# Semaphores cleared by ranges, and the second phase's sample in four groups of 32 partitions

**Profile.** One profiled execution on the slowest core, in us unless ns is written; L12 is line 12 of the kernel. 1 busy time (PEld: TensorE's weight loads), 2 busy tenths in 40 slices (PEclk: granted clock), 3 DMA queues, 4 the chain that ended last, 5 costly groups with the idle time before them and its releaser, 6 DMA issues. The chain is left out here.

```text
span 1787.1 us, 39439 instructions; the slowest of 8 cores (1764.6 to 1787.1 us)
## 1 busy us (share of the span) xinstructions
PE 1477.1 (83%) x16320; PEld 1064.9 (60%) x16320; DVE 1095.2 (61%) x1987; ACT 773.6 (43%) x1369; POOL 423.2 (24%) x317
## 2 busy tenths in 40 slices
PE   3898998999949769999999999988774699589587
PEld 2566666656525457777777777777663455266344
DVE  4887777877657356666666666666646442245442
ACT  4555566544444134444444544443332322244431
POOL 0212221210116243333333333322320122100011
PEclk7999999999969869999999999999887799689789
DMA  6253343367573232322222223223451810450350
GB/s 162 105 188 127 141 143 131 137 185 249 192 226 135 91 100 80 90 73 73 73 79 80 84 75 95 61 73 96 127 174 56 255 64 20 129 182 15 117 170 26
DMA packets 136682, 208.94 MB, mean 117 GB/s; under 512 B 57948, under 2 KB 61676, under 8 KB 136504
## 3 DMA queue, kind: packets, MB, share of 16 engines
q1 hardware_dynamic: 136504, 206.41, 36.9%
HBM read 146.10 MB, written 60.28 MB: 115 GB/s over the span
## 5 line engine op out<-in xcount | busy, mean ns | idle before, releaser
L1738 ACT CAST a_tu<-a_pm 128x512 f16<-128x512 f32 x192 | 113.3, 590 | 229.7 <-PE a_pu L1424 229.2
L619 POOL TENSOR_TENSOR a_rn<-a_ss,a_minus_half 128x8 f32<-128x8 f32 x34 | 82.8, 2436 | 397.1 <-DVE a_ss L693 397.1
L789 PE MATMUL a_pk<-a_wk,a_mix_high 128*128 128x512 f32 x272 | 149.6, 550 | 22.7 <-DVE a_wk_low L829 19.2
L1944 DVE TENSOR_TENSOR a_sc<-a_psc,masks 128x512 f32<-128x512 f32 x128 | 82.5, 686 | 114.7 <-PE a_psc L1382 96.3
L1868 POOL TENSOR_TENSOR a_sc<-a_sc,masks 128x512 f32<-128x512 f32 x64 | 93.5, 1462 | 240.2 <-DVE a_sc L1944 240.2
L1422 PE MATMUL a_pm<-a_tu,a_mp 128*128 128x64 f16 x1536 | 120.1, 195 | 29.3 <-DVE a_mp L1984 29.3
L1984 DVE TENSOR_TENSOR a_mp<-a_pm,masks 128x512 f16<-128x512 f32 x192 | 124.5, 681 | 24.9 <-PE a_pm L1412 24.7
L1422 PEld LDWEIGHTS a_pm<-a_tu,a_mp 128*128 128x128 f16 x1536 | 101.1, 99 | 58.0 <-DVE a_mp L1984 41.5
L1424 PE MATMUL a_pu<-a_mp,a_tu 128*128 128x64 f16 x1536 | 119.0, 195 | 0.0
L1738 ACT CAST a_tu<-a_pu 128x512 f16<-128x512 f32 x192 | 114.7, 598 | 0.0
L790 PE MATMUL a_pk<-a_wk,a_mix_low 128*128 128x512 f32 x272 | 108.1, 397 | 0.0
(11 more groups left out here) (502 smaller groups left out, 4139.7 us busy)
## 6 DMA issues: line engine op xcount, KB each, us to landing
factors<-a_stage SPq DMA_DIRECT2D x110, 256.0 KB, 2.4
a_wr<-in_a_w_in SPq DMA_DIRECT2D x8, 2048.0 KB, 9.2
a_xs<-in_x_tiles SPq DMA_DIRECT2D x21, 516.0 KB, 4.0
tok_b<-a_bh SPq DMA_DIRECT2D x34, 256.0 KB, 2.5
tok_k<-a_kh SPq DMA_DIRECT2D x34, 256.0 KB, 4.2
a_fac_a<-factors SPq DMA_DIRECT2D x16, 512.0 KB, 4.1
a_fac_t<-factors SPq DMA_DIRECT2D x16, 512.0 KB, 4.3
a_fac_k<-factors SPq DMA_DIRECT2D x16, 512.0 KB, 5.4
```

The costliest lines, as they stand in the source:

```text
L619: nc.gpsimd.tensor_tensor(rn[:, :], ss[:, :], minus_half[:, :].to_broadcast([P, HH]), ALU.pow).then_inc(rn_ready, 1)
L789: nc.tensor.matmul(out, high[:, j, :], w_high[:, j, cols], start=(j == 0), stop=False)
L1738: last = nc.scalar.copy(half_cols(tu[t % 2][:, group[g], i, :], b, i), src)
L1944: nc.vector.tensor_tensor(sc[:, 0:2 + t % 2:1 + t % 2, 4 * q + e:4 * q + 4:2, :], psc[e][:, :].rearrange("p (i n c) -> p n i c", i=2, n=2) ...
```

**Timings so far.**

| | us |
|---|---|
| median of three runs (lowest, highest) | 1784.64 (1783.02, 1789.71) |
| the profiled execution | 1788.81 |
| its span on the slowest core, number 7 | 1787.1 |
| spans of the eight cores | 1764.6 to 1787.1 |
| busy: PE, DVE, ACT, POOL | 1477.1, 1095.2, 773.6, 423.2 |
| semaphore clears (count): POOL, ACT, DVE, PE | 116, 115, 114, 113 |
| second phase: release of its block to release of the next | 499.2 to 620.7 |

**Reference program.**

```python
def _rwkv7_mixer(x, shift0, wkv0, mu, w_in, ...):
    xprev = jnp.concatenate([shift0[:, None, :], x[:, :-1]], axis=1)
    dx = xprev - x
    xr, xw, xk, xv, xa, xg = (x + dx * mu[j] for j in range(6))
    ...
    v = xv @ w_in[2]
    gate = jax.nn.silu(xg @ w_in[3])
    ...                      # scan over the tokens gives o
    o = normalized(o) * gn_g + gn_b
    bonus = (jnp.sum(r_h * k_h * r_k, -1, keepdims=True) * v_h)
    out = ((o + bonus) * gate) @ w_out
```

**Modification.** There are two edits. In `clear_semaphores` the semaphores' numbers are gathered into runs of neighbours, and ScalarE alone clears each run with one instruction. In `phase_a2` the loop over tiles is one shorter, and the sample gets buffers, loads, products and stores of its own, in the layout of the later phases: 32 token columns (16 real) against 256 channels in each of four groups, the full fp32 values against the rounded weight and their bf16 copies against the weight's remainder. Its mixing stands on GpSimd, its two products on TensorE in the second half of the first tile.

```diff
--- before.py
+++ after.py
@@ -179,28 +179,16 @@
 
 def clear_semaphores(nc, sems):
 
+    numbers = sorted(s.num for s in sems)
+    starts = [n for n in numbers if n - 1 not in numbers]
+    ends = [n + 1 for n in numbers if n + 1 not in numbers]
     block = nc.Block()
     with block:
 
-        @block.gpsimd
-        def _(pool):
-            for s in sems[0::4]:
-                pool.sem_clear(s)
-
         @block.scalar
         def _(act):
-            for s in sems[1::4]:
-                act.sem_clear(s)
-
-        @block.vector
-        def _(dve):
-            for s in sems[2::4]:
-                dve.sem_clear(s)
-
-        @block.tensor
-        def _(pe):
-            for s in sems[3::4]:
-                pe.sem_clear(s)
+            for first, end in zip(starts, ends):
+                act.sem_clear(range(first, end))
 
 
 def gemm(nc, out, xT, w, cols):
@@ -863,8 +851,19 @@
         v = [sb(f"v{i}", [P, D]) for i in range(2)]
         g, gmul, gadd, piece = (sb(n, [P, D]) for n in ("g", "gmul", "gadd", "piece"))
 
...
+        s_out = tuple(bank("s_out" + k)[:, 0:QUARTER] for k in "vg")
...
@@ -876,7 +875,7 @@
         v_stored = [sem(f"v_stored{i}") for i in range(2)]
         gmul_stored, gadd_stored = sem("gmul_stored"), sem("gadd_stored")
 
-        TILES = T + 1 - PRE
+        TILES = T - PRE
         halves = [slice(h * HALF, (h + 1) * HALF) for h in range(2)]
         blocks = lambda w: w.rearrange("(j p) n -> p j n", p=P)
         cuts = WeightCuts(nc, sem, [(blocks(io["a_w_in"][0, i]), w, w_low, halves[h]) for h in range(2)
@@ -900,10 +899,25 @@
             load_x(0)
             cuts.load(sp, 0)
             load_x(1)
+            sp.dma_start(s_x[:, :, :], io["x_tiles"][T, :, :, 0:LANES + 1]).then_inc(s_x_loaded, 16)
             for i in range(1, 4):
                 cuts.load(sp, i)
             for i, name in enumerate(("a_gn_g", "a_gn_b")):
                 sp.dma_start(par[:, i, :], io[name].to_broadcast([P, D])).then_inc(par_loaded, 16)
+            for i, name in enumerate(("a_gn_g", "a_gn_b")):
+                for k in range(GROUPS):
+                    sp.dma_start(s_par[lanes(k), i, :], io[name][:, channels_of(k)].to_broadcast([LANES, QUARTER])).then_inc(s_par_loaded, 16)
+            sp.wait_ge(s_zeroed, 1)
+            for k in range(GROUPS):
+                heads = slice(k * NH // GROUPS, (k + 1) * NH // GROUPS)
+                sp.dma_start(s_bonus[tokens_of(k), :], io["bonus"][T * P:T * P + DSEQ, heads]).then_inc(s_bonus_loaded, 16)
+
+            def s_store():
+                for src, name, ready, value in ((s_v, "tok_v", s_v_ready, 1), (s_gadd, "gate_add", s_gadd_ready, 1), (s_g, "gate_mul", s_gmul_ready, 1)):
+                    sp.wait_ge(ready, value)
+                    for k in range(GROUPS):
+                        sp.dma_start(io[name][(T - PRE) * P:(T - PRE) * P + DSEQ, channels_of(k)], src[tokens_of(k), :]).then_inc(s_stored, 16)
+
             for t in range(TILES):
 
                 wait(sp, bv_ready, t * 2)
@@ -916,6 +930,9 @@
                 sp.dma_start(io["gate_mul"][rows(t), :], gmul[:, :]).then_inc(gmul_stored, 16)
                 sp.wait_ge(gadd_ready, t * 2 + 2)
                 sp.dma_start(io["gate_add"][rows(t), :], gadd[:, :]).then_inc(gadd_stored, 16)
+                if t == 1:
+                    s_store()
+            sp.wait_ge(s_stored, 16 * 3 * GROUPS)
             for i in range(2):
                 sp.wait_ge(v_stored[i], 16 * ((TILES + 1 - i) // 2))
             for stored in (gmul_stored, gadd_stored):
@@ -931,10 +948,25 @@
                 gemm_of_parts(nc, bank[h][:, :], mixes[k][t % 2], w, halves[h],
                               before=(lambda j: cuts.wait_for_block(pe, 2 * h + k, j)) if t == 0 else None).then_inc(filled, 1)
 
+            def s_product(k):
+
+                pe.wait_ge(s_mix_ready, k + 1)
+                pe.wait_ge(s_rough_ready, k + 1)
+                w, w_low = ((wv, wv_low), (wg, wg_low))[k]
+                for mat, src in ((w.bitcast(F32), s_whole[k]), (w_low, s_rough[k])):
+                    for j in range(NB):
+                        for i in range(GROUPS):
+                            last = nc.tensor.matmul(s_out[k][lanes(i), :], src[:, j, :], mat[:, j, channels_of(i)],
+                                                    start=(j == 0 and src is s_whole[k]), stop=(j == NB - 1 and src is s_rough[k]),
+                                                    tile_position=(0, i * LANES))
+                last.then_inc(s_filled, 1)
+
             for t in range(TILES):
                 for h in range(2):
                     for k in (V, G):
                         product(t, h, k)
+                        if t == 0 and h == 1:
+                            s_product(k)
 
         @block.scalar
         def _(act):
@@ -957,6 +989,9 @@
             cuts.take_high(act, 2)
             cuts.take_high(act, 3, range(2))
             high_and_rough(1, (V,))
+            for k in (V, G):
+                act.wait_ge(s_mix_ready, k + 1)
+                nc.scalar.copy(s_rough[k][:, :, :], s_whole[k][:, :, :]).then_inc(s_rough_ready, 1)
             cuts.take_high(act, 3, range(2, 4))
             for t in range(TILES):
                 if 0 < t < TILES - 1:
@@ -975,6 +1010,11 @@
 
                         cuts.wait_for(act, 3)
                     nc.scalar.activation(g[:, halves[h]], pg[h][:, :], ACT.Silu).then_inc(g_ready, 1)
+                if t == 0:
+                    act.wait_ge(s_filled, 1)
+                    nc.scalar.copy(s_v[:, :], s_out[V]).then_inc(s_v_ready, 1)
+                    act.wait_ge(s_filled, 2)
+                    nc.scalar.activation(s_g[:, :], s_out[G], ACT.Silu).then_inc(s_g_ready, 1)
 
         @block.gpsimd
         def _(pool):
@@ -993,18 +1033,29 @@
                     pool.wait_ge(high_ready[k], t + 1)
                     nc.gpsimd.tensor_tensor(low[:, :, :], whole[k][:, :, :], high[:, :, :].bitcast(F32), ALU.subtract).then_inc(low_ready[k], 1)
 
+            def s_mix():
+
+                pool.wait_ge(s_x_loaded, 16)
+                pool.wait_ge(mu_loaded, 16)
+                nc.gpsimd.tensor_tensor(s_dT[:, :, :], s_x[:, :, 0:LANES], s_x[:, :, 1:LANES + 1], ALU.subtract).then_inc(s_dx_ready, 1)
+                pool.wait_ge(s_dx_ready, 1)
+                for k in (V, G):
+                    nc.gpsimd.tensor_tensor(s_whole[k][:, :, :], s_dT[:, :, :], mu[:, (3, 5)[k], :].unsqueeze(2).to_broadcast([P, NB, LANES]),
+                                            ALU.mult).then_inc(s_scaled, 1)
+                for k in (V, G):
+                    pool.wait_ge(s_scaled, k + 1)
+                    nc.gpsimd.tensor_tensor(s_whole[k][:, :, :], s_whole[k][:, :, :], s_x[:, :, 1:LANES + 1], ALU.add).then_inc(s_mix_ready, 1)
+
+            nc.gpsimd.memset(s_bonus[:, :], 0.0).then_inc(s_zeroed, 1)
             low_parts(0)
             make_dx(1)
+            s_mix()
             low_parts(1)
             make_dx(2)
             tools = MaskTools(nc, pool, mask_order)
             build_tile_masks(nc, m, tools)
-            for t in range(2, TILES):
-                low_parts(t)
-                if t + 1 < TILES:
-                    make_dx(t + 1)
-                if t == 2:
-                    build_level_masks(nc, m, tools)
+            low_parts(2)
+            build_level_masks(nc, m, tools)
 
         @block.vector
         def _(dve):
@@ -1048,11 +1099,28 @@
             mix(1, (G,))
             dve.wait_ge(par_loaded, 32)
 
+            def s_gates():
+                by_head = lambda ap: ap.rearrange("p (h n) -> p h n", n=HD)
+                dve.wait_ge(s_bonus_loaded, 16 * GROUPS)
+                dve.wait_ge(s_par_loaded, 16 * 2 * GROUPS)
+                dve.wait_ge(s_v_ready, 1)
+                nc.vector.tensor_tensor(by_head(s_gadd[:, :]), by_head(s_v[:, :]), s_bonus[:, :].unsqueeze(2).to_broadcast([P, NH // GROUPS, HD]),
+                                        ALU.mult).then_inc(s_bv_ready, 1)
+                dve.wait_ge(s_bv_ready, 1)
+                nc.vector.tensor_tensor(s_gadd[:, :], s_gadd[:, :], s_par[:, 1, :], ALU.add).then_inc(s_sum_ready, 1)
+                dve.wait_ge(s_sum_ready, 1)
+                dve.wait_ge(s_g_ready, 1)
+                nc.vector.tensor_tensor(s_gadd[:, :], s_gadd[:, :], s_g[:, :], ALU.mult).then_inc(s_gadd_ready, 1)
+                dve.wait_ge(s_gadd_ready, 1)
+                nc.vector.tensor_tensor(s_g[:, :], s_g[:, :], s_par[:, 0, :], ALU.mult).then_inc(s_gmul_ready, 1)
+
             cuts.wait_for(dve, 3)
             for t in range(TILES):
                 if 0 < t < TILES - 1:
                     mix(t + 1)
                 gates(t)
+                if t == 0:
+                    s_gates()
 
 
 LEVELS = (2, 4, 8, 16, 32, 64)
```

(9 more changed lines are left out.)

**Predicted.** No engine bounds the whole: semaphore clears bound the boundaries, TensorE the second phase's end. Clears 12.9 plus second phase 12.5 make 25.4 us, taking the 1784.6 us median to 1759 us, range 1751 to 1770.

**Outcome.** The kernel now needs 1.2% less time.

| | before | after |
|---|---|---|
| median of four runs (lowest, highest), us | 1783.83 (1782.45, 1789.71) | 1764.20 (1761.48, 1767.42) |
| the profiled execution; its span, slowest core | 1788.81; 1787.1, core 7 | 1764.51; 1762.8, core 2 |
| mean of the eight cores' spans in it | 1778.0 | 1753.4 |
| busy on the slowest core: PE, DVE, ACT, POOL | 1477.1, 1095.2, 773.6, 423.2 | 1462.9, 1084.8, 767.5, 421.6 |

The ratio after to before is 0.9884, with a 95% interval of 0.9856 to 0.9912: 20.7 us less (15.7 to 25.7). The forecast was 25.4 less and 1759; the profiled executions differ by 24.3 us. The time is that of the slowest core, which in both profiled executions stood 9 us above the mean of the eight. The mean is the steadier measure; from here a phase is given as the mean over the eight cores of one profiled execution each.

What follows compares the result with a forecast made beforehand.

Steps and rivals of the forecast that it cites:

- Clears: At the six phase boundaries, TensorE's 113 single clears (13.6 us) go and ScalarE's 11 range clears (0.7 us) come: net -12.9 us.
- 0.067 us if a range costs what a single one costs: Price assumed for each of ScalarE's 11 range clears at the phase boundaries, 0.7 us in all.
- rival C: At the boundaries ScalarE walks a range semaphore by semaphore, 470 at 0.067 us, 31.5 us: kernel 5.4 us slower, 1790; chance 3%.
- The phase's sum: Second phase: fourth tile's 22.2 us saved on TensorE, less the second tile starting 9.7 us later, gains 12.5 us.
- The idle time ahead of the first small product: Second phase, first tile: TensorE idles about 3.7 us until ScalarE's late bf16 copy of the sample is ready.
- rival A: Second phase: small product fills the weight wait, second tile only 4.5 us late, gain 30.6 us, time 1754; chance 8%.
- What makes it later: Second phase: GpSimd's mixing slowing VectorE's weight splitting (+1.3 us) and the sample's input load (+0.5 us) delay the second tile.
- Two products: 8.7 us: The sample's two small products on TensorE in the second phase, 4.3 us each by a fifth-phase twin.
- The 4.15 us of weight wait: TensorE's waits for gate weight pieces in the first tile's last quarter before the change: 1.68, 1.37 and 1.10 us.
- Rival B: Second phase: short runs and GpSimd hold up the weights, second tile 15.5 us late, gain 19.6 us, time 1765; chance 12%.
- Rival D: TensorE's clock falls after about 3.7 us idle and stays low, 0.61 us lost a step, 44 us, time 1803; chance 2%.
- Edits priced at nothing: Second phase: sample's small loads, stores, vector and scalar operations and masks stay covered; last bonus load with 1 to 4 us left.

**Why the prediction was right, and which of its terms missed.**

- **Clears: right in kind, one term mis-sized.** The forecast was -12.9 us, measured -11.0. The step that failed is "0.067 us if a range costs what a single one costs": the eleven ranges took 133 to 363 ns, 2.5 us together, in place of 0.7. A range does grow with its length, as rival C had it, but by 4.3 ns a semaphore and not 67, so that all 474 together cost less than a fifth of 13.6 us.
- **The phase's sum: right.** -12.8 us measured, -12.5 forecast; the second tile 9.6 us later, 9.7 forecast. TensorE had no gap to speak of from there on (21.91 busy of 22.20 us), so the tile that goes is worth its whole length. That 9.7 came out as 9.6 is in part luck, as the terms below show.
- **The idle time ahead of the first small product: right**, 3.4 us in the mean (about 3.7 forecast), ended by the copy that was named; early copies took it away. Of rival A nothing happened by itself.
- **Terms that cancelled.** The step "What makes it later" failed: the +1.3 us for the mixing and the +0.5 for the load both measured nothing. The GpSimd operations took up to 1.66 us beside VectorE and not 0.72, and VectorE lost some 0.4 us on each of four steps, but its waits ahead of them were long enough. "Two products: 8.7 us" was too small: they took 5.8 + 4.5 in the mean, the first one 1.4 more than at full clock. The 4.15 us of weight wait was core 7's, the one core that the prediction read; in the mean the fourth product had waited 2.1 us, and on three cores it had run its first blocks at the lower clock, together 2.7 us that went. The sum of the parts: 5.8 + 4.5, idle 3.4, less 2.7, and less 1.4 for the third product, which ended earlier than before (35.9 us after the release, 37.3 before): 9.6. Why it ends earlier wasn't tested. 0.7 of it is there at the first product's start already (14.9, 15.6 before), and over the ten profiles the third product ends at 35.7 to 37.3, so that one execution's scatter can do it.
- **Rival B**, the weight stream: out. Behind the first small product no core waits for a weight piece after, and the two kernels without mixing and load start the second tile no earlier.
- **Rival D**, the clock: its fall came. The prediction's "against" (waits of 1.1 to 1.7 us ran at 1.00) holds for core 7, and had not excluded it for a wait of 3.7; other cores of the same trace showed it after waits of 1.8 to 3.6. It lasted through the small product and not 32 steps a tile. The clock was 1.00 in both later tiles.
- **Edits priced at nothing: right.** SyncE's issues after, core 2, the sample's twelve stores and the last bonus load:

```profile
583.11 2.74 SPq L919 DMA_DIRECT2D tok_v<-a_s_v  x4
585.89 1.81 SPq L919 DMA_DIRECT2D gate_add<-a_s_gadd  x4
587.74 1.81 SPq L919 DMA_DIRECT2D gate_mul<-a_s_g  x4
589.59 0.42 SPq L924 DMA_DIRECT2D a_bonus<-bonus  x1
```

VectorE's gates after, the last tile's two halves:

```profile
591.25 0.69 DVE L1080 TENSOR_TENSOR a_gadd<-a_v,a_bonus 128x512 f32<-128x512 f32 x1 [8.53 <-DMA a_bonus<-bonus]
...
593.19 0.68 DVE L1087 TENSOR_TENSOR a_gadd<-a_gadd,a_g 128x512 f32<-128x512 f32 x1
...
598.01 0.69 DVE L1080 TENSOR_TENSOR a_gadd<-a_v,a_bonus 128x512 f32<-128x512 f32 x1 [4.15 <-ACT a_v L1004]
```

VectorE waits 8.53 us for the load behind the twelve stores, is done at 593.9 and idle again until 598.01: 4.15 us are left, at the upper end of the 1 to 4 forecast.

- **The total.** Against the profiled execution's -24.3 the forecast of -25.4 was 1.1 too large: 1.9 too much for the clears, 0.3 too little for the phase, the rest scatter of the other phases. The medians differ by 19.6 and the ratio gives 20.7 (15.7 to 25.7); that the median came 5.2 us above the forecast is no more than the same kernel moved between its two measurements.

**What to carry to other kernels.**

Work put into a wait is covered only if all that it needs is ready when the wait begins: find the last of its inputs in the producer's own order, since an idle time ahead of it can cost twice, once as time and once in the clock of what follows. Read a wait that is to be filled on all cores: here it was 4.15 us on the slowest and 2.1 in the mean. Semaphores set back one by one cost as long as the slowest queue takes for its share (up to 3.6 us a boundary here); by ranges they cost tenths of a microsecond, least with the ranges shared out. Where only the slowest of several cores is timed, compare edits of 10 us by phases averaged over the cores.

**What the hardware showed that was not expected.**

- A clear of a range grows with its length: on ScalarE 41 ns for one semaphore, 133 for 23 or 24, 164 for 29, 234 for 46, 252 for 49, 359 for 75 (the lengths 23 to 46 are worked out from how many semaphores each phase has). On TensorE 31 took 277 ns, on GpSimd 213, on ScalarE 182.
- After 2.5 to 4.1 us of idleness the first small product took 6.0 to 7.3 us on six of eight cores (granted clock 0.68 over it on core 2, 0.50 and then 0.78 on core 0); on the other two, idle for 3.0 and 3.6 us, it took 4.5. In the kernel before a wait of 1.98 us was enough on core 1 (0.50 over the 6.2 us behind it), as were 2.06 on core 4 and 1.80 on core 6. The length of the idle time alone doesn't tell which; what does was not settled.
- Some 1000 short runs loaded ahead of three quarters of the weight cost nothing that can be seen: the second phase took 106.3 us without, 106.0 with, the mixing left out in both.
